# Cached keys of a streaming encoder step: split in a buffer of their own, early in their position, and turned right behind the product K

### Which function is being tuned?

```python
n = rms_norm(h, g_mix)                    # 128 rows x 1024
z = n @ w_in                              # K and V: 512 columns each
kd = rope(kd); vd = vd
kds = concatenate([cache_diff_k, kd_s])   # 16 + 256 cached rows, 4 heads x 2 x 64
vds = concatenate([cache_diff_v, vd_s])
d_s = diff_attention(qd_s, kds, vds, ...)
# every matmul operand is kept as two f16 numbers, hi and lo, with x = hi + lo
```

### Which lines change?

The cached keys are split in `KNX`, an overlay on the place in `keys_values` of the keys of tile 16, which are written only behind the last position. ScalarE's `cached_hi` moves from the middle of the position to its beginning, ahead of the squares and the norm of the next rows, and no longer waits for the turn of the keys before; VectorE's `cached_lo` moves to the beginning too. TensorE turns the cached block behind step 5 (between K and V) and no longer behind step 6 (in V); ScalarE copies it out right behind the keys of the position before, and `key_hi` no longer waits for it. The order of the two PSUM banks for turns follows.

```diff
+        KNX = Overlay(keys_of(KV, T_CACHED - 1).rearrange("p h n -> p (h n)"))(0, HC * P, f16)....
...
@@ VectorE, each position
                     u1, u2, c = U_OF.get(i - 1), U_OF.get(i - 2), slices_of(i)
+                    if i in CACHED_AT:
+                        cached_lo(CACHED_AT.index(i))
                     if 0 < i < NPOS - 1 and kind(i) != "halo":
                         norm_lo(i + 1)
...
                         reduce_pair(u1, 1)
-                    if i in CACHED_AT:
-                        cached_lo(CACHED_AT.index(i))
@@ ScalarE, key_hi
-                    if i in CACHED_AT:
-                        act.wait_ge(xk_ok, CACHED_AT.index(i) + 1)
@@ ScalarE, cached_hi
                     act.wait_ge(cache_in[n], 32)
-                    act.wait_ge(kdt_ok, K_OF[CACHED_AT[n] - 1] + 1)
                     if n == 0:
                         act.wait_ge(o_out, 2 * NU)
-                    nc.scalar.activation(KN[:, :, 0:HD]...
+                    else:
+                        act.wait_ge(xk_ok, n)
+                    nc.scalar.activation(KNX[:, :, 0:HD]...
@@ ScalarE, each position
+                    if i in CACHED_AT:
+                        cached_hi(CACHED_AT.index(i))
                     if 0 < i < NPOS - 1 and kind(i) != "halo":
                         squares(i + 1)
                         norm_hi(i + 1)
...
                     if i - 1 in K_OF:
                         kT_out(i - 1)
+                    if i in CACHED_AT:
+                        cached_kT_out(CACHED_AT.index(i))
...
-                    if i in CACHED_AT:
-                        cached_hi(CACHED_AT.index(i))
...
-                    if i in CACHED_AT:
-                        cached_kT_out(CACHED_AT.index(i))
                     if "K" in c and i != 2:
                         key_hi(i)
@@ TensorE, each position
                         scores(u2, 3)
+                    if i in CACHED_AT:
+                        cached_transposes(CACHED_AT.index(i))
                     products(5)
...
                     products(6)
-                    if i in CACHED_AT:
-                        cached_transposes(CACHED_AT.index(i))
```

More of the change, by code:

```diff
@@ L196, in __init__ @@
                 order += [("KD", K_OF[i - 1])]
+            if i in CACHED_AT:
+                order += [("KX", CACHED_AT.index(i))]
             if i - 1 in U_OF:
                 order += [("QD", U_OF[i - 1])]
-            if i in CACHED_AT:
-                order += [("KX", CACHED_AT.index(i))]
             if 0 < i < NPOS - 1:
@@ L325, in phase_project @@
         assert at <= 45184
+        KNX = Overlay(keys_of(KV, T_CACHED - 1).rearrange("p h n -> p (h n)"))(0, HC * P, f16).rearrange("p (h n) -> p h n", h=HC)
         CT = L(45184, HC * VD, f32).rearrange("p (h e) -> p h e", e=VD)
@@ L738, in cached_lo @@
                     dve.wait_ge(x_hi, n + 1)
-                    nc.vector.scalar_tensor_tensor(KN[:, :, HD:P].rearrange("p (h c) d -> p h c d", c=2),
+                    nc.vector.scalar_tensor_tensor(KNX[:, :, HD:P].rearrange("p (h c) d -> p h c d", c=2),
                                                    CT[:, 0:HDIF, :].rearrange("p h (c d) -> p h c d", d=HD), col(S_A0),
-                                                   KN[:, :, 0:HD].rearrange("p (h c) d -> p h c d", c=2), ALU.mult, ALU.subtract)
+                                                   KNX[:, :, 0:HD].rearrange("p (h c) d -> p h c d", c=2), ALU.mult, ALU.subtract)
                     nc.vector.scalar_tensor_tensor(values_of(KV, T_CACHED + n, 1)[:, :, 0:VD], CT[:, HDIF:2 * HDIF, :],
@@ L1107, in cached_hi @@
                     act.wait_ge(cache_in[n], 32)
-                    act.wait_ge(kdt_ok, K_OF[CACHED_AT[n] - 1] + 1)
                     if n == 0:
                         act.wait_ge(o_out, 2 * NU)
-                    nc.scalar.activation(KN[:, :, 0:HD].rearrange("p (h c) d -> p h c d", c=2),
+                    else:
+                        act.wait_ge(xk_ok, n)
+                    nc.scalar.activation(KNX[:, :, 0:HD].rearrange("p (h c) d -> p h c d", c=2),
                                          CT[:, 0:HDIF, :].rearrange("p h (c d) -> p h c d", d=HD), ACT.Copy, scale=col(S_A0))
@@ L1247, in cached_transposes @@
                     pe.wait_ge(x_lo, n + 1)
-                    turn(bank(("KX", n)), lambda h: KN[:, h, :], HC, xk_ok)
+                    turn(bank(("KX", n)), lambda h: KNX[:, h, :], HC, xk_ok)
                 def product(i, c, part):
```

### What does the profiler show before the change?

The page is one execution under the profiler, slowest core; times in us unless marked ns, Lnnn a source line. Parts: engine busy times, 40 slices in busy tenths (PEclk is TensorE's granted clock), DMA queues, the critical chain, the costliest instruction groups (busy, mean ns, idle before and its releaser), DMA issues. The chain is left out here.

```text
span 799.7 us, 12712 instructions; the slowest of 8 cores (781.6 to 799.7 us)
## 1 busy us (share of the span) xinstructions
PE 657.6 (82%) x4946; PEld 440.8 (55%) x4946; DVE 540.9 (68%) x1095; ACT 415.5 (52%) x653; POOL 219.8 (27%) x240
## 2 busy tenths in 40 slices
PE   1397788986888899997779984495949999999995
PEld 0143444543443444443557784374637877777885
DVE  2996953565655333324488896977798899999634
ACT  3344933466465544442347893617755566666611
POOL 1011051111012111111023444704454444444430
PEclk9999998999899878886668997588977888888897
DMA  8841101102412321101401000935365555550001
GB/s 264 266 140 60 30 10 47 37 27 57 101 30 63 82 58 36 47 7 27 149 1 55 2 2 1 272 99 140 124 211 158 159 158 158 159 159 1 1 1 55
DMA packets 45941, 69.02 MB, mean 86 GB/s; under 512 B 4020, under 2 KB 33172, under 8 KB 45882
## 3 DMA queue, kind: packets, MB, share of 16 engines
q1 hardware_dynamic: 45882, 68.22, 30.2%
HBM read 62.70 MB, written 2.75 MB: 82 GB/s over the span
## 5 line engine op out<-in xcount | busy, mean ns | idle before, releaser
L1268 PE MATMUL z_ps<-w_in_hi_lo,normT_hi 128*128 128x512 f16 (+1 forms) x352 | 141.8, 403 | 12.7 <-issue 4.5
L1269 PE MATMUL z_ps<-w_in_hi_lo,normT_hi 128*128 128x512 f16 (+1 forms) x352 | 141.1, 401 | 0.0
L1270 PE MATMUL z_ps<-w_in_hi_lo,normT_lo 128*128 128x512 f16 (+1 forms) x352 | 141.0, 401 | 0.0
L2685 PE MATMUL gate_up_ps<-ffn_inT_hi,w_in_hi_lo 128*128 128x264 f16 x352 | 106.8, 303 | 3.1 <-DVE ffn_inT_lo L2323 1.8
L2686 PE MATMUL gate_up_ps<-ffn_inT_lo,w_in_hi_lo 128*128 128x264 f16 x352 | 107.0, 304 | 0.0
L2687 PE MATMUL gate_up_ps<-ffn_inT_hi,w_in_hi_lo 128*128 128x264 f16 x352 | 106.9, 304 | 0.0
L1268 PEld LDWEIGHTS z_ps<-w_in_hi_lo,normT_hi 128*128 128x128 f16 x352 | 37.0, 105 | 56.0 <-issue 28.4
L1270 PEld LDWEIGHTS z_ps<-w_in_hi_lo,normT_lo 128*128 128x128 f16 x352 | 36.9, 105 | 45.1 <-issue 20.7
L2234 POOL TENSOR_TENSOR w_in_hi_lo<-gate_up,w_in_hi_lo 128x512 f16<-128x512 f32 x31 | 35.1, 1160 | 94.3 <-ACT w_in_hi_lo L2538 94.3
L1269 PEld LDWEIGHTS z_ps<-w_in_hi_lo,normT_hi 128*128 128x128 f16 x352 | 37.0, 105 | 38.7 <-issue 18.2
L594 DVE SCALAR_TENSOR_TENSOR norm_hi_lo<-x_tile,row_stats,norm_hi_lo 128x1024 f16<-128x1024 f32 x18 | 23.1, 1284 | 50.7 <-ACT norm_hi_lo L971 50.7
(11 more groups left out here) (361 smaller groups left out, 1711.8 us busy)
## 6 DMA issues: line engine op xcount, KB each, us to landing
x_tile<-in_x SPq DMA_DIRECT2D x18, 512.0 KB, 4.6
gate_up<-in_w_gate SPq DMA_DIRECT2D x8, 1024.0 KB, 8.9
gate_up<-in_w_up SPq DMA_DIRECT2D x8, 1024.0 KB, 12.2
down<-in_w_down SPq DMA_DIRECT2D x8, 1024.0 KB, 7.8
keys_values<-in_w_in SPq DMA_DIRECT2D x6, 1024.0 KB, 11.3
w_in_hi_lo<-in_w_out SPq DMA_DIRECT2D x4, 1024.0 KB, 9.0
w_out_hi_lo<-in_w_gate SPq DMA_DIRECT2D x3, 1024.0 KB, 8.0
w_out_hi_lo<-in_w_up SPq DMA_DIRECT2D x3, 1024.0 KB, 11.9
```

What stands on the lines that cost most here:

```text
L1268: nc.tensor.matmul(out, xh, wh, start=kc == 0, stop=False)
L1269: nc.tensor.matmul(out, xh, wl, start=False, stop=False)
L1270: last = nc.tensor.matmul(out, xl, wh, start=False, stop=kc == KC - 1)
L2685: nc.tensor.matmul(out, FH[x][:, k, c], nh, start=k == 0, stop=False)
```

### What were the times without the change?

| | |
|---|---|
| time, median of 3 runs (lowest, highest) | 801.41 us (797.72, 816.58) |
| the profiled execution: its own time, its span (core 6) | 801.5 us, 799.7 us |
| spans of cores 0 to 5 | 781.6 to 783.7 us, granted clock 0.884 to 0.890 |
| spans of cores 6 and 7 | 799.7 and 799.5 us, granted clock 0.856 |
| TensorE busy over the span | 657.6 us (82%) |
| core 2, 180 to 380 us: TensorE's turns waited for VectorE, L742 | 5.4 us in 3 waits |
| the same: turns waited for ScalarE, L1118 | 2.3 us in 3 waits |
| cached hi split on ScalarE, L1111 and L1113 (keys, values) | 0.71 us each |
| cached lo split on VectorE, L739 and L742 | 0.74 and 1.75 us |

### What was predicted before the run?

TensorE was taken to bound the projection; removing stops and clock dips gives 11.9 us, counted as 11 on core 2 and perhaps 8 on cores 6 and 7. Some 10 to 11 us reach the end: 791 us, between 779 and 799.

### What happened to the run time?

Run time went down by 2.9%.

| | before | changed |
|---|---|---|
| time, median of 4 runs (lowest, highest) | 799.57 us (796.4, 816.58) | 776.76 us (773.9, 778.47) |
| ratio, 95% interval | | 0.9711 (0.9623 to 0.9798) |
| profiled execution: its own time, span of the slowest core | 801.5, 799.7 us | 773.9, 772.1 us |
| spans of cores 0 to 5 | 781.6 to 783.7 us | 770.2 to 772.1 us |
| spans of cores 6 and 7 | 799.7, 799.5 us | 771.8, 770.8 us |

The ratio cannot be understood without one fact: in the profiled execution of before, cores 6 and 7 ran the rest of the projection at a granted clock of 0.81, a state that comes and goes between executions of the same kernel, and none of the four executions of before ended under 796.4 us. Cores 0 to 5 of the two profiles are 11 us apart.

What follows compares the result with a forecast made beforehand.

Steps and rivals of the forecast that it cites:

- The stops of 1.79 and 0.76 us: Projection positions 9 to 11: TensorE waits for the cached lo split and the copy of that turn, 7.7 us in all.
- Behind the stops the clock falls: Positions 9 to 11: granted clock falls for some microseconds after each stop, 0.69 in one 5 us stretch; 1.00 without stops.
- the sum of 11.9 us for stops and clock: Three cached positions: gain if all stops and clock dips go, 48.35 - 3 x 12.15 = 11.9 us.
- A position with cached work takes 12.15 us at TensorE's pace: Positions 9 to 11: 11.7 us as in position 12 without cached work, plus about 0.45 us for eight more turns.
- The split ahead of the norm delays ScalarE's chain by about 1.3 us: Cached positions: squares, norm, rotation and turned rows move back 1.3 us against 1.35 slack; may cost half a microsecond per position.
- The split ends about 5 us into the position: Cached positions: ScalarE's two pieces and VectorE's two end about 5 us in, before K's second half ends at 5.65 us.
- Cores 6 and 7, the slowest, run at 0.81 and gain perhaps 8 us: From the third cached position on, 12.15 us of work takes 15 us there; some 10 to 11 us reach the end.
- Cores 6 and 7 show 0.81 from about 262 us on: Projection: the time from which these two cores were said to have the lower clock of 0.81.
- The strongest way to a slower end: Denser matmuls bring 0.81 to all cores, 25 us sooner; time near 806 us; chance 0.03 for slower by over 2%.

### Why was the prediction right on a core and wrong on the chip's time?

**The main cause.** TensorE bounds the projection, and its path through the three positions that also carry cached keys became 11.6 us shorter (36.7 us instead of 48.35, on core 2). The cached keys are now split before TensorE needs them, and their turn (the transpose on TensorE) is copied out before its PSUM bank is wanted, so TensorE no longer stops for either. About 8.2 us of it are the stops, and 3.4 us the granted clock that fell behind them: with the stops filled by throwaway matmuls the clock stayed at 1.00 and the same work took 44.9 us. Cores 4 and 5 of the kernel before had the stops without the fall and took 45.1 us, so they gained 8.4 us here. At the end cores 0 to 5 all gained 10 to 12 us; core 2 spans 771.3 us instead of 782.0. Cores 4 and 5 ended the projection 2 to 3.5 us ahead of core 2 in the kernel before and lost that lead again by the end, which was not worked out.

The other half of the measured 22.8 us is not this shorter path. In the profiled execution of the kernel before, cores 6 and 7 ran the rest of the projection at 0.81 and ended it 15.3 us later than core 2 of the same execution, and none of its four executions ended under 796.4 us. In the four of the changed kernel no core had a mean clock under 0.879, where cores 6 and 7 of before had 0.856. On a chip where 10 of 11 executions of the kernel before were free of such cores, the two medians are 780.13 and 769.45 us, a ratio of 0.9853 (0.9823 to 0.9883).

**Point by point.**
- *The stops of 1.79 and 0.76 us are on the path, 7.7 us in all.* Right. In the changed kernel these stops are gone, and with a stop of 3.03 us put back in each position the three take 51.1 us and the kernel 791.48 us.
- *Behind the stops the clock falls, and that goes too.* Right on six cores: on core 2 the sum of 11.9 us for stops and clock measured 11.6. On cores 4 and 5 the clock had stayed at 1.00 behind the same stops, and there was only the stops' share to gain. The Trainium skill, "TensorE: Matmul & The Clock Gate", Part 1, says that the array's clock is gated down to 1.2 GHz when TensorE is idle and released by activity; by that rule, the traces agree, with 0.50 for a stretch of 2 us of matmuls that began some 2 us after a stop of 3.03 us, and 1.00 after one of 0.76 us.
- *A position with cached work takes 12.15 us at TensorE's pace.* Nearly right: 12.15 to 12.29 us.
- *The split ahead of the norm delays ScalarE's chain by about 1.3 us, and it just fits.* Right, to within 0.2 us: the sum left 0.05 us of slack (0.9 + 0.45 - 1.3). ScalarE was 0.27 us ahead of TensorE instead of 1.11 us in one position, with TensorE not waiting for the copied rows; behind each of the other two TensorE waited 0.13 us for them.
- *The split ends about 5 us into the position.* Ready earlier, at 4.3 us: VectorE's second piece takes 0.75 us and not 1.75; it no longer runs beside GpSimd's large add (below).
- *Cores 6 and 7, the slowest, run at 0.81 and gain perhaps 8 us, so 10 to 11 us reach the end and the time is 791 us, 779 at the least.* This step failed. It took the 0.81 of two cores in one profile for a trait of the kernel that the change would leave, and laid an 11 us gain on a time which that level had set. Cores 6 and 7 gained 28 to 29 us and not 8, since no core of the changed kernel's profile had the level in the projection. It comes and goes between executions: on one and the same chip the unchanged kernel took 778.67 and 785.19 us without cores at such a low mean clock, and 802 to 819 us with them. The base of the sum should have been the slowest of the other cores, 783.7 us of span and 1.8 us more for the time of an execution (801.5 against 799.7 us): 785.5 - 11 = 774.5 us, which lies within the measured 773.9 to 778.47 us. That base is chosen after the result; the one execution with cores listed could not show how often the level comes.
- *Cores 6 and 7 show 0.81 from about 262 us on.* Read too early. At 262 to 266 us they fell to 0.51 to 0.64 for some 4 us, much as cores 0 to 3 did, and were back at 1.00 until 270 us. They stand at 0.81 from about 271 us on, with one more fall at 280 us.
- *The strongest way to a slower end: denser matmuls bring 0.81 to all cores.* It did not happen: all eight cores of the changed kernel's profile are wholly busy at 1.00 from 240 to 320 us. Nor do stops bring the level: by the mean clocks, it was in none of four executions with stops of 3.03 us put into the changed kernel, and in one of five with the stops of the kernel before filled.

Whether the change makes the level rarer is open: on one chip one of six executions of the changed kernel had cores at such a low mean clock, and 11 of 17 of the unchanged kernel. What decides in which executions a pair of cores takes that level was not found.

### What carries over to other kernels?

A short stop of the engine that bounds a phase costs its own time and may cost about half as much again in clock: price it by the distance between two like instructions of neighbouring positions (16.1 us against 11.7), not by the wait alone, and on more than one core, as here two of eight kept their clock. Where a buffer and an order change together, ask which of them the runs can tell from the other. Here the buffer alone moved nothing; with the new order as well, but TensorE's turn of the cached keys in its old place, the three positions took 39.2 us, and with the turn early too 36.7 us. And before a gain is laid on the chip's time, look at the clock of every core: when two of eight stand lower, work out the path on the others too and give the range both ends.

### What did the runs show of the hardware?

VectorE and GpSimd got in each other's way. The lo split of the cached values on VectorE, core 2 before, ran beside GpSimd's add of the rotation:

```profile
242.72 0.73 DVE L739 SCALAR_TENSOR_TENSOR k_split<-keys_values,scales,k_split 128x512 f16<-128x512 f32 x1
243.38 1.75 DVE L742 SCALAR_TENSOR_TENSOR keys_values<-keys_values,scales 128x512 f16<-128x512 f32 x1
```

```profile
242.88 1.70 POOL L538 TENSOR_TENSOR z_keys_values<-z_keys_values,rotated_part 128x512 f32<-128x512 f32 x1 [4.02 <-DVE rotated_part L633]
```

and in the changed kernel, neither beside a large instruction of the other:

```profile
238.56 0.75 DVE L743 SCALAR_TENSOR_TENSOR keys_values<-keys_values,scales 128x512 f16<-128x512 f32 x1
```

```profile
244.27 1.27 POOL L539 TENSOR_TENSOR z_keys_values<-z_keys_values,rotated_part 128x512 f32<-128x512 f32 x1 [4.03 <-DVE rotated_part L634]
```

VectorE took 1.0 us more, which is more than half of the 1.79 us stop that waited for this instruction, and GpSimd 0.43 us more. GpSimd's add had begun while VectorE's piece before, of the usual 0.73 us, was still running, so its delay may come from that one. This was read from the traces and not tried by itself. The Trainium skill, "SBUF — State Buffer", Who interferes with whom, says that a VectorE instruction with two SBUF inputs contends with a GpSimd instruction that reads SBUF, and one of them waits for the other; the traces agree.

The level of 0.81 takes pairs of cores at some times and all eight at others. In the projection of the kernel before, cores 6 and 7 stood at 0.81 from 285 us to its end while 4 and 5 were at 1.00. From 640 to 680 us, in the last phase, all eight cores of the kernel before and of the changed one stood at 0.81, while in the changed kernel with TensorE's turn of the cached keys put back in its old place cores 0 and 1 had 0.96 and the other six 0.81. A pair that keeps the higher clock there ends some 10 us sooner (762.2 and 764.2 us against 770.8 to 773.4). The Trainium skill, "TensorE: Matmul & The Clock Gate", Part 1, tells of a current limit that takes the whole die of four cores to 13/16 (0.8125) of the clock once three of its cores run dense matmuls. The number agrees. The whole die does in the last phase of two profiles, and does not in the projection, where the eight cores of the changed kernel were wholly busy for 80 us at 1.00; there the measurement decides.
